# VectorE's chunk endings and layer-norm halves as a line of jobs, and the distance products issued a batch sooner

**Trace summary.** The page is one execution under the profiler, slowest core; times in us unless marked ns, Lnnn a source line. Parts: engine busy times, 40 slices in busy tenths (PEclk is TensorE's granted clock), DMA queues, the critical chain, the costliest instruction groups (busy, mean ns, idle before and its releaser), DMA issues.

```text
span 683.9 us, 13608 instructions; the slowest of 8 cores (678.5 to 683.9 us)
## 1 busy us (share of the span) xinstructions
PE 612.9 (90%) x4440; PEld 235.9 (34%) x4440; DVE 372.3 (54%) x740; ACT 390.7 (57%) x515; POOL 126.0 (18%) x193
## 2 busy tenths in 40 slices
PE   2889988997979999999889899999898989999990
PEld 0356532332223333333333333333232333344440
DVE  2188743326363445355864827274748264578457
ACT  0155578884765666757547466756574867632210
POOL 3258542011001101111111111102110101113022
PEclk9999999998999999999999999999999999999996
DMA  8987719664014333341383353134754314317303
GB/s 126 139 143 116 102 35 161 115 125 62 1 17 79 62 62 64 63 63 16 79 176 82 79 122 49 23 61 93 163 147 101 60 28 62 63 62 187 61 1 123
DMA packets 26772, 57.60 MB, mean 84 GB/s; under 512 B 3024, under 2 KB 5200, under 8 KB 26448
## 3 DMA queue, kind: packets, MB, share of 16 engines
q0 software_dynamic: 21520, 39.36, 37.8%
q1 hardware_dynamic: 5184, 17.38, 7.2%
HBM read 86.65 MB, written 8.39 MB: 139 GB/s over the span
## 4 chain that ended last, share of the span: by engine, by line
PE 78%; DVE 8%; issue 5%; ACT 5%; DMA 3%; POOL 0%; DVEq 0%; ACTq 0%; POOLq 0%
PE PS L257 77%; ACT PT L266 3%; DVE PT L269 2%; DMA SZ<-ws 2%; DMA XT<-xT 1%; ACT G L266 1%; DVE WR L269 1%; DVE D L827 1%; PE PS L405 1%; DVE QB L272 0%; DVE STT L574 0%; DVE G L272 0%; DVE TR L816 0%; DVE O L269 0%; DVE T L272 0%
## 5 line engine op out<-in xcount | busy, mean ns | idle before, releaser
L266 ACT ACTIVATE PT<-PS 128x1024 bf16<-128x1024 f32 (+1 forms) x304 | 293.4, 1018 | 113.7 <-PE PS L257 107.5
L257 PE MATMUL PS<-XT,WROT 128*128 128x512 bf16 x896 | 222.2, 384 | 2.0 <-DVE G L272 1.8
L257 PE MATMUL PS<-PT,VX 128*64 128x512 bf16 (+3 forms) x688 | 99.9, 368 | 26.1 <-DVE PT L269 23.5
L257 PEld LDWEIGHTS PS<-XT,WROT 128*128 128x128 bf16 x896 | 77.6, 98 | 116.7 <-issue 42.9
L276 POOL DMA_DIRECT2D WROT<-wg x100 | 53.4, 537 | 309.0 <-PE PS L257 307.8
L272 DVE SCALAR_TENSOR_TENSOR G<-G,PS 128x512 f32<-128x512 f32 x64 | 43.0, 682 | 83.7 <-PE PS L257 74.0
L257 PE MATMUL PS<-QB,KB 64*128 64x512 bf16 x512 | 80.9, 383 | 6.2 <-ACT PT L266 5.8
L266 ACT ACTIVATE G<-PS,CVH 128x512 f32<-128x512 f32 x64 | 44.0, 688 | 71.4 <-PE PS L257 63.1
L257 PE MATMUL PS<-SZ,XT 128*128 128x384 bf16 (+1 forms) x256 | 58.0, 372 | 17.0 <-DMA XT<-xT 17.0
L257 PE MATMUL PS<-SZ,WR 128*128 128x512 bf16 x256 | 65.0, 386 | 1.2 <-ACT G L266 1.2
L257 PE MATMUL PS<-WR,T 128*128 128x512 bf16 x256 | 60.5, 380 | 0.2 <-DVE T L269 0.2
(11 more groups left out here) (68 smaller groups left out, 448.3 us busy)
## 6 DMA issues: line engine op xcount, KB each, us to landing
WROT<-wg POOLq DMA_DIRECT2D x100, 256.0 KB, 6.3
T<-x SPq DMA_DIRECT2D x8, 512.0 KB, 5.4
out<-T SPq DMA_DIRECT2D x8, 512.0 KB, 2.9
QB<-x SPq DMA_DIRECT2D x6, 512.0 KB, 6.0
out<-QB SPq DMA_DIRECT2D x6, 512.0 KB, 3.4
SZ<-ws POOLq DMA_DIRECT2D x8, 256.0 KB, 8.7
XT<-xT POOLq DMA_DIRECT2D x2, 1024.0 KB, 10.5
WR<-wo POOLq DMA_DIRECT2D x8, 256.0 KB, 18.4
```

Source lines behind the costliest of these rows:

```text
L257: s.op("pe", lambda e: e.matmul(out, lhsT=lhsT, rhs=rhs, start=start, stop=stop, skip_group_check=skip), reads=reads, writes=writes)
L266: s.op("act", lambda e: e.activation(out=out, in_=in_, func=func, **kw), reads=reads, writes=writes)
```

**Timings so far.**

| what | value |
|---|---|
| time, median of 3 runs | 685.99 us (684.99 to 686.03) |
| the profiled execution's own time | 685.42 us |
| span of its slowest core | 683.9 us |
| TensorE matmuls busy | 612.9 us (90%) |
| ScalarE busy | 390.7 us (57%) |
| VectorE busy | 372.3 us (54%) |
| GpSimd busy | 126.0 us (18%) |
| mean granted TensorE clock, core by core | 0.974 to 0.986 |
| chain that ended last | TensorE 78%, VectorE 8%, issue 5%, ScalarE 5%, DMA 3% |

**Task.**

```python
h = x @ w_in                              # 1024 -> 4608, split as below
qa, ka, va, za, qb, kb, vb, zb, ga, gb = split(h)
ya = windowed_sink_attention(qa, ka, va, sink)   # 8 heads, 2 kv heads, |t-s| <= 128
                                                 # s = qk/8 - slope*dist ; softmax with a sink logit
ya = (ya * silu(za)) @ w_proj_a
qh, kh = rope(rms_norm(qb)), rope(rms_norm(kb))
yb = global_attention(qh, kh, vb)                # 8 heads, 2 kv heads, all 2048 keys
yb = (yb * silu(zb)) @ w_proj_b
y = (sigmoid(ga + b_a) * ya + sigmoid(gb + b_b) * yb) @ w_out
out = layer_norm(2**0.25 * x + y, ln_g, ln_b)
```

**Modification.** The reciprocals and the final product of a chunk, and the two layer-norm passes of tiles 0 to 14 (of tiles 12 and 13 the first only), are no longer tied to a fixed tick. They are put at the end of one list, `jobs`, and each tick emits one job from its front. A tick emits none if the batch two ahead of the present one is a local step, unless a projection is waiting for a chunk's result. A chunk's ending first emits jobs until no more than one earlier chunk is unfinished. The transpose that spreads the reciprocals over the tile R moves from `rec` to `final`. The distance product of a local step is emitted up to two batches ahead instead of one, except where the batch between them ends a chunk. Window 1 changes the order of its chunks. The distance in instructions from which two instructions of one engine need no semaphore between them grows from 8 to 24.

```diff
--- before.py
+++ after.py
@@ -76,7 +76,7 @@
         if p.eng == o.eng and not o.dma:
             if p.eng == "pe":
                 return False
-            if o.pos - p.pos > 8:
+            if o.pos - p.pos > 24:
                 return False
         return True
 
@@ -430,7 +430,7 @@
                     tag, mms, fin = fill.pop(0)
                     if tag[0] == "PJ":
                         while any((4 * tag[1] + c_, tag[3]) not in final_done for c_ in range(4)):
-                            tick()
+                            tick(True)
                     cur[0] = [tag, mms, fin, bank, 0]
                 tag, mms, fin, bank, i = cur[0]
                 mms[i](bank)
@@ -531,10 +531,15 @@
         def later(k, fn):
             due.setdefault(now[0] + k, []).append(fn)
 
-        def tick():
+        jobs = []
+        quiet = [False]
+
+        def tick(force=False):
             now[0] += 1
             for fn in due.pop(now[0], []):
                 fn()
+            if jobs and (force or not quiet[0]):
+                jobs.pop(0)()
             if bg:
                 bg.pop(0)[1]()
             elif slow:
@@ -587,11 +592,11 @@
                     s.op("dve", lambda e: e.tensor_scalar(out=SM[:, st, 2:3], in0=MV[:, st, 0:1], scalar1=SM[:, st, 1:2],
                                                           scalar2=-1.0, op0=ALU.mult, op1=ALU.mult),
                          reads=[("MV", st), ("SM", st, 1)], writes=[("SM", st, 2)])
-                if t < 12:
-                    later(2, norm)
-                elif t < 15:
-                    later(1, norm)
+                if t < 15:
+                    jobs.append(norm)
                 else:
+                    while jobs:
+                        jobs.pop(0)()
                     norm()
 
             def part(lo, hi):
@@ -628,7 +633,7 @@
                     later(4, shift)
                 elif t < 15:
                     gain(0, 2)
-                    later(1, store)
+                    jobs.append(store)
                 else:
                     gain(0, 1)
                     scale(1, 2)
@@ -739,6 +744,7 @@
         XBK, YBK = 4, 5
         st_n = [0]
         it_n = [0]
+        its_done = [0]
 
         class Step:
             def __init__(self, it, kind, c, Q, idx, last):
@@ -807,6 +813,8 @@
         def epilogue(kind, c, Q):
             k = it_n[0] % 2
             it_n[0] += 1
+            while it_n[0] > 2 and its_done[0] < it_n[0] - 2:
+                jobs.pop(0)()
             ch = (0 if kind == "A" else 4) + c
             ensure([("Z", ch, Q)])
             sz, zk = SZ[:, Q % 2, ch, :], ("SZ", ch, Q % 2)
@@ -827,16 +835,18 @@
                     s.op("dve", (lambda q, f, o: lambda e: e.tensor_copy(
                         out=D[32 * q:32 * q + 32, k, f, :], in_=D[32 * o:32 * o + 32, k, f, :]))(q, f, o),
                         reads=[("D", k, o, f)], writes=[("D", k, q, f)])
+
+            def final():
                 s.op("dve", lambda e: e.transpose(
                     out=R[:, k, :], in_=D[:, k, :, :].rearrange("p f c -> p (f c)").unsqueeze(2).to_broadcast([128, 16, 32])),
                     reads=[("D", k, q, f) for q in range(4) for f in range(2)], writes=[("R", k)])
 
-            def final():
                 tt("dve", sz, O[:, k, :], R[:, k, :], ALU.mult, [("O", k), ("R", k), RG_SZ], [zk])
                 final_done.add((ch, Q))
-
-            later(1, rec)
-            later(2, final)
+                its_done[0] += 1
+
+            jobs.append(rec)
+            jobs.append(final)
             return turn
 
         def make(its):
@@ -857,7 +867,8 @@
 
         windows = [[("B", 0, 0), ("B", 1, 0), ("B", 2, 0), ("A", 0, 0), ("A", 1, 0), ("B", 3, 0), ("A", 2, 0), ("A", 3, 0)]]
         for Q in range(1, 4):
-            windows.append([(kd, c, Q) for c in range(4) for kd in ("BA" if Q == 1 else "AB")])
+            windows.append([(kd, c, Q) for c in range(4) for kd in "AB"])
+        windows[1] = [("B", 0, 1), ("A", 0, 1), ("B", 1, 1), ("A", 1, 1), ("B", 2, 1), ("A", 2, 1), ("A", 3, 1), ("B", 3, 1)]
         all_b = [(w, bt) for w, its in enumerate(windows) for bt in batches(make(its))]
         
         weights = [1.0 for _ in all_b]
@@ -956,6 +967,7 @@
         started = 1
         carry = 0.0
         owed = []
+        biased = set()
         for i, (w, bt) in enumerate(all_b):
             if i < len(closing):
                 closing[i]()
@@ -971,8 +983,11 @@
                 owed.clear()
             if bt[-1].last:
                 turn = epilogue(bt[-1].kind, bt[-1].c, bt[-1].Q)
-            for st in all_b[i + 1][1] if i + 1 < len(all_b) else ():
-                st.bias()
+            for k in (i + 1, i + 2):
+                if k < len(all_b) and k not in biased and (k == i + 1 or not all_b[i + 1][1][-1].last):
+                    biased.add(k)
+                    for st in all_b[k][1]:
+                        st.bias()
             if bt[-1].last:
                 turn()
             rem = sum(len(f[1]) for f in fill) + (len(cur[0][1]) - cur[0][4] if cur[0] is not None else 0)
@@ -981,11 +996,13 @@
             carry = share - n_mm
             pump(n_mm)
             left_b[w] -= weights[i]
+            quiet[0] = i + 2 < len(all_b) and all_b[i + 2][1][0].kind == "A"
             tick()
             if i + 1 < len(all_b) and all_b[i + 1][0] != w:
                 while slow:
                     slow.pop(0)()
                 window_fill(w + 1)
+        quiet[0] = False
         switch(RG_Q1)
         load_x(15)
         banks[:] = [6, 7, 0, 1, 2, 3, 4, 5]
@@ -995,7 +1012,7 @@
             add_wo(t)
         while pump(4):
             tick()
-        for _ in range(14):
+        while jobs or due:
             tick()
         s.emit(es)
     return nc
```

**After the run.** Change in run time: -3.0%.

The changed kernel takes 665.62 us (median of 4 runs, 664.49 to 665.73) beside 686.01 us for the kernel before. The ratio is 0.9696, 95% interval 0.9672 to 0.972: 20.4 us saved. Ratios are taken from undisturbed runs alone and medians from all runs, so a ratio can differ slightly from the quotient of the two medians.

The account below looks back on a forecast made before the run. TensorE was taken to bound the kernel between 130 and 600 us, stopped nearly only by waits for local steps' distance products. 686 less 16 (waits) less 2 (clock) plus 1 (added cost) gave 669 us, range 659 to 681.

Parts of the forecast that it names:

- The mechanism that it named: Attention loop, 130 to 600 us: endings ahead in VectorE's in-order queue delay local steps' distance products; TensorE waits 23.5 us.
- The term for the waits: TensorE's 19 waits for distance products of local steps, 23.5 us: two thirds of them go, 16 us saved.
- a third of the product waits: Share of the 23.5 us left, because a local chunk's first product still stands behind the gate product and evictions.
- The term for the clock: Two stretches with most gaps lost 3.4 and 3.0 us of granted clock; fewer gaps give 2 us back.
- The way to a slower kernel: Jobs pile up behind local steps, delaying projections or x tiles: some ten waits of 2 us, about 690 us; chance 0.07.
- The 1 us put down for semaphores within VectorE and for a longer hold of the row sums' bank: Cost of the change: more semaphores within VectorE and the row sums' bank held longer, perhaps 1 us added.

**Why the prediction was right.**

The prediction was 669 us (659 to 681), from 16 us of waits and 2 us of clock saved and 1 us added; measured were 665.62 us, 20.4 us below the kernel before. The mechanism that it named is the one that the runs show. The sizes of its terms were off, and that the sum came so near is in part luck.

**The main cause.** VectorE works in the order in which its instructions were emitted, and the kernel before emitted the ending of a chunk (and often a layer-norm pass of 1.28 us) between the first and the second distance product of the local chunk that followed. TensorE waited 23.5 us in all for such products, 18.7 us of it at second steps; in the changed kernel 1.9 us of these waits are left. The cleanest proof is a pair of kernels that differ in one line of code: both have endings and layer-norm passes in a line of jobs and products issued one batch ahead. If the line is also served next to local steps, TensorE waits 18.1 us for products (7.2 us at second steps and 8.6 us at third ones, where the later transpose to R now stands ahead) and the kernel takes 678.89 us (0.9869 of the time before); if it pauses there, 3.6 us and 666.28 us (0.9691).

**Which part of the change did it.** The two parts stand in for each other; their gains do not add. The earlier issue alone took 671.4 us (0.9764), the line with its pause alone 666.28 us (0.9691), both together 665.62 us (0.9696). The earlier issue adds nothing to the line with the pause, and the pause adds nothing to the earlier issue with the line (666.77 us, 0.9698, without it). The new chunk order adds nothing either (664.93 us, 0.9673, with the old one).

**The term for the waits was mis-sized twice, and the errors offset.** The prediction left a third of the product waits in place, because evictions and the gate product would still stand ahead of a first product. No row stood behind that third: first steps had only 2.3 of the 23.5 us before the change. Only 1.9 us stayed, one wait at a first step. But the prediction counted no wait that could come in their place, and two did: for the gate product `O` at a chunk's end, from 1.4 to 7.6 us, and for evictions (VectorE taking matmul results out of PSUM), from 1.8 to 3.7 us. The longest, 3.5 us, is where two local chunks follow one another: the list had been held back, and the trace shows 2.8 us of an older chunk's ending as a block in front of `O`. With the pause taken out of the changed kernel the waits for `O` were 2.9 us. Net, TensorE's waits in the loop fell by 13.9 us, where 16 us had been forecast: that these are close is luck.

**The term for the clock was too small.** It was put at 2 us, of the 6.4 us that the prediction had read as lost in two stretches. In the loop of the slowest core the same matmuls were busy 475.41 us before and 469.33 us after, 6.1 us less. Behind some of the long waits the granted clock reads 0.50, 1.2 instead of 2.4 GHz: behind one of 2.39 us four matmuls took 1.82 us, against 1.04 us where the wait is gone; behind one of 2.05 us eight took 3.51 us, against 1.89 us behind one of 0.85 us. The Trainium skill, "TensorE: Matmul & The Clock Gate", Part 1, says that the gate follows how busy the array has recently been and lets half of the pulses through when it has not been; the trace agrees, with matmuls 1.75 and 1.86 times as long. The length of the wait alone does not settle it: behind the wait of 2.39 us the clock fell on five of the eight cores, and behind one of 2.30 us on none. What else decides is not shown here. So the size varies by core. On core 6, the slowest before, the clock stood at half for 17.1 us of the loop; on core 7 for 6.8 us before and 3.4 us after; half of the 13.7 us between core 6 before and core 7 after is 6.8 us, near the 6.1 us measured. Core 7 gained only 2.5 us in the matmuls of its loop, and 15.7 us in its span. The saving of the slowest core is about two thirds waits and one third clock.

**The layer-norm passes count as well.** With the endings alone in the line, its pause kept, products one batch ahead and the passes at their fixed ticks, the kernel took 673.36 us (0.9798); with the passes in the line as well it took 666.28 us (0.9691). So of 3.1 per cent 2.0 come without the passes and 1.1 with them; the passes alone in the line were not tried. At their fixed ticks they cost 1.5 us of waits at the distance products (5.1 less 3.6 us), 2.4 us at the gate product (11.0 less 8.6 us), and clock behind it. The prediction had named both for the products only.

**The way to a slower kernel** that the prediction gave, jobs piling up behind local steps and emitted together, is there, but small: 8 waits for `O`, 7.6 us in all, one of them over 1.5 us. They pile up in front of a chunk's ending, which first emits what is left of older ones, and not only where a projection waits. A slower kernel needed ten places of 2 us beyond what was saved. The 1 us put down for semaphores within VectorE and for a longer hold of the row sums' bank is not seen: TensorE has no wait for the transposed row sums in the loop, and VectorE's busy time went from 372.3 to 374.1 us. No run tests that term by itself.

**What to carry to other kernels.**

When an engine with half its time free still makes the busiest engine wait, look in its timeline at what was emitted just ahead of the instruction that is waited for; work without a deadline goes behind it, or the instruction itself goes ahead. Here either of the two alone gave three quarters of the gain or more. Work that is held back must be let out with care where its own deadline comes, here at the next chunk's end. A wait of two microseconds on TensorE could cost more than its length, because the granted clock fell behind some of them: in the runs here each microsecond less of waits for products, `O` and evictions, on the slowest core, came with 1.5 to 2.1 us less of time (20.4 us for 13.5 us in the changed kernel).

**What was not expected of the hardware.**

The clock's share: with the layer-norm passes at their fixed ticks, a single wait of 2.05 us cost another 1.62 us in the eight matmuls behind it (3.51 less 1.89 us); the clock fell there on all eight cores. A wait of 0.85 us at the same place, in the kernel with the passes in the line, cost nothing. And the same wait can cost clock on one core and none on another: in the kernel before, that of 2.39 us (2.38 us on some cores) did so on five of eight. What decides it stays open.
